# Projection weights of a hybrid attention and mLSTM layer laid out per partition, and three steps moved in the order of its middle stage

## The chip, the cores and the metric

One Trainium2 chip, all 8 cores, one sample of the batch per core, no traffic between the cores. The metric is the device time of the slowest core in microseconds (us).

## The reference

```python
h  = layer_norm(x) * ln_in_g + ln_in_b            # x: 2048 x 1024, and 256 context tokens
u  = h * (1 + scale) + shift                      # shift, scale, gate = silu(c) @ w_ada + b_ada
q_a, kv_a, k_r, z_a, x_m, o_m, z_m = split(u @ w_in)      # 256,128,32,512,512,512,512 columns
# attention group: q from rms_norm(q_a) @ w_qb, k and v from rms_norm(kv_a) @ w_kvb,
#   k_r rotated by row and column angle and shared over 8 heads, 2048 x 2304 softmax
# mLSTM group: conv, silu, headwise q, k, v and gates, chunked scan backward and forward
y  = concat(att * silu(z_a), hb * silu(z_m)) @ w_out      # hb: sigmoid(o_m) * scan, normalised
out = layer_norm(2**0.25 * h + gate * y) * ln_g + ln_b
```

## The kernel before

It is written by hand for the five engines, each with its own instruction list, in three blocks that end with a meeting of all engines. Tokens are held as 18 tiles of 128 (2 of context, 16 latent); features lie on the partitions.

**Front stage** (about the first 121 us on the slowest core). SyncE loads the rows of x; VectorE and GpSimd normalise them, TensorE transposes them, and they are modulated into `uT`. Before that can be done, four loads of `w_ada` (`wadab`, 2 MB of float32 each, turned into bf16 on the way) must arrive. They are issued first on GpSimd's DMA queue (line 254), and behind them on the same queue the two halves of the x_m weights, `wxm`, which the profile names by its tile `rope` (line 256, `w_in` columns in two groups of 256). TensorE's projection (line 383) waits for `d_wxm`, and SyncE's seventh load of x (`load(6)`, line 222) waits for `d_wxm[0]` as well. Later in this stage GpSimd issues the load of `WBa[:, :, 0:416]` (line 302), and copies four groups of 8 columns of k_r within `WBa` so that one matmul gives k_r and its swapped form (line 333).

**Middle stage** (121 to 298 us). 36 chunk steps of the mLSTM scan (18 backward, 18 forward) are woven with a list of 83 projection tasks. The function `plan()` writes the order out for all engines: per chunk n it gives `out n`, `qk n+2`, `scores n+1`, half of the due projection tasks, `state n+1`, and the other half, by a cost per task. The tasks `projA` are for each block b of 512 tokens: `kv` (line 1066, copied out by ScalarE, line 1150), `kr` (rotary part of the key, multiplied with the tables by VectorE, lines 1240 and 1241, into one scratch `rtm`), `q` (two halves), `stk` and `stq` (the mean squares, matmuls at line 1029 over squares that GpSimd makes at line 962), and then VectorE's scaling (lines 1261 and 1267). Tasks g and g+2 share one PSUM bank, so task g waits until task g-2 has been copied out. `state n` (line 1093) multiplies with `Vw`, which GpSimd's `weigh(n)` makes (line 949). In the list of GpSimd the sum of the two rotary products (line 967, into `Kh`) stands directly behind the square of the second half of q, inside `project`, and the next `weigh` behind it. VectorE waits for the sum of the block before (`p_rope`) before it overwrites `rtm`.

The weights of z_a (`WBb`, line 992) are loaded by GpSimd after task 5 and once the rotary tables have arrived; those of o_m (`WBa`, line 995) and z_m (`WBb`, line 998) follow when the buffers are free.

The order of tasks and steps from chunk 8 on is, before:

```
STATE8 OUT8 QK10 SCORES9 22:stq3 23:kr4 STATE9 24:q4.0 OUT9 QK11 SCORES10 25:stk4 26:q4.1
STATE10 27:stq4 28:za OUT10
```

and of GpSimd's list: `sq q1.0, load WBb, sq q1.1, rotary 1, weigh 4, sq kv2, weigh 5` in block 1, and `sq kv4, weigh 9, weigh 10, sq q4.0, sq q4.1, rotary 4, weigh 11` in block 4.

**Attention stage** (298 us to the end). 288 score steps, each with one exponential of 128x1024 on ScalarE (line 1880), the products, the output projection with `wout` (line 1735, loaded by GpSimd in two halves), and the final normalisation.

Of the kernel before, what the change touches and what calls it, by code (L numbers as in the profile page):

```python
# [51 lines left out]
def build_nc():  # L52
# [8 lines left out]
    cc_d = dram("ccT", [128, 8, 2])  # L61
    vecs_d = dram("vecs", [128, NV])
    wada_d = dram("w_ada", [D, 3 * D])
    win_d = dram("w_in", [D, 2464])
    wqb_d = dram("w_qb", [128, 2, 4, 256])
    wkvb_d = dram("w_kvb", [128, 2, 8, 64])
    wout_d = dram("w_out", [D, D])
    wgate_d = dram("w_gate", [128, 12, 16])
    bgate_d = dram("b_gate", [1, 16])
    rows_d = dram("rows", [4, D])  # L70
    rope_d = dram("rope", [2, 32, T_LAT])
    out_d = dram("out", [T_LAT, D], out=True)
    gate_d = nc.dram_tensor("gate_scratch", [D], F32, kind="Internal").ap()
    win_v = win_d.rearrange("(c p) n -> p c n", p=128)

    def sbx(stack, name, shape, dt=F32):
        return stack.enter_context(nc.sbuf_tensor(name, list(shape), dt))
# [106 lines left out]
    d_vecs, d_cc, d_bgb, d_wg, d_wxm = sem("d_vecs"), sem("d_cc"), sem("d_bgb"), sem("d_wg"), [sem("d_wxm%d" % i) for i in range(2)]  # L184
    d_wada = [sem("d_wada%d" % i) for i in range(6)]
    d_xt = [sem("d_xt%d" % i) for i in range(6)]
    d_wba, p_watt = sem("d_wba"), sem("p_watt")
    d_in, p_in, p_pre, v_pre, d_pre = sem("d_in"), sem("p_in"), sem("p_pre"), sem("v_pre"), [sem("d_pre%d" % i) for i in range(2)]
    p_const, p_set, p_bd = sem("p_const"), sem("p_set"), sem("p_bd")
    a_scc, v_bias, v_AB = sem("a_scc"), sem("v_bias"), sem("v_AB")  # L190
# [23 lines left out]
    with nc.Block() as block:  # L214
# [31 lines left out]
        def _(eng):  # L246
            e = Eng(eng)
# [5 lines left out]
            for c in range(4):  # L253
                eng.dma_start(out=wadab[:, 2 * c:2 * c + 2, :], in_=wada_v[:, 2 * c:2 * c + 2, 0:2048]).then_inc(d_wada[c], 16)
            for i in range(2):
                eng.dma_start(out=wxm[:, :, 256 * i:256 * i + 256], in_=win_v[:, :, C_XM + 256 * i:C_XM + 256 * i + 256]).then_inc(d_wxm[i], 16)
            eng.affine_select(out=ident_f[:], in_=ones_f[:], pattern=[[-1, 128]], compare_op=ALU.is_equal,
                              fill=0.0, base=0, channel_multiplier=1).then_inc(p_const, 1)
            e.wait_ge(p_const, 3)
# [39 lines left out]
                                      op0=ALU.add, op1=ALU.mult).then_inc(p_xn, 1)  # L299

            normalise(5)
            eng.dma_start(out=WBa[:, :, 0:416], in_=win_v[:, :, 0:416]).then_inc(d_wba, 16)
            normalise(6)
            e.wait_ge(d_in, 32)
            for t in (gin, bin_):
# [22 lines left out]
            e.wait_ge(t_ring, gno["ada", 0, 0] + 1)  # L328
            for i in range(2):
                eng.dma_start(out=wadag[i], in_=wada_v[:, 4 * i:4 * i + 4, 2048:3072]).then_inc(d_wada[4 + i], 16)  # L330
            e.wait_ge(d_wba, 16)
            for to, fr in SWAP:
                eng.tensor_copy(out=WBa[:, :, 416 + to:424 + to], in_=WBa[:, :, C_KR + fr:C_KR + fr + 8]).then_inc(p_watt, 1)
            plus_shift(0)
            for n in range(1, 4):
                e.wait_ge(v_pre, n)
# [497 lines left out]

    projA = [("kv", 0, 0), ("kr", 0, 0), ("stk", 0, 0), ("kv", 1, 0)]
    for b in range(1, 5):
        projA += [("kr", b, 0), ("q", b, 0), ("stk", b, 0), ("q", b, 1)]
        if b < 4:
            projA.append(("kv", b + 1, 0))
        projA.append(("stq", b, 0))  # L840
        if b == 1:
            projA.append(("row", 0, 0))
# [80 lines left out]
    with nc.Block() as block:  # L923
# [15 lines left out]
        @block.gpsimd  # L939
        def _(eng):  # L940
            e = Eng(eng)

            def weigh(n):
                dd, ti = chunks[n]
                e.wait_ge(a_tab, 4)
                if n >= 2:
                    e.wait_ge(t_u, n - 1)
                    e.wait_ge(t_num, nlat[n - 2])
                eng.tensor_tensor(out=Vw[n % 2][:, :, 0:129], in0=Vtm[:, ti, :, 0:129],  # L949
                                  in1=wt[:, dd, ti, :].unsqueeze(2).to_broadcast([128, 4, 129]), op=ALU.mult).then_inc(p_vw, 1)  # L950

            def project(g):
                kind, b, f = projs[g]
                t0, N = BLOCKS[b]
                if kind in ("kv", "q"):
                    c = 2 if kind == "kv" else f
                    e.wait_ge(a_pj, pfree[g][1])
                    if kind == "kv" and b >= 1:
                        e.wait_ge(t_pj, pno["stk", b - 1, 0] + 1)
                    if kind == "q" and b >= 2:  # L960
                        e.wait_ge(t_pj, pno["stq", b - 1, 0] + 1)
                    eng.tensor_tensor(out=sq[:, c, 0:N], in0=raw_of(c, b)[:, 0:N], in1=raw_of(c, b)[:, 0:N], op=ALU.mult).then_inc(p_sq, 1)
                    if kind == "q" and f == 1:
                        e.wait_ge(v_rope, b)
                        e.wait_ge(v_pj, pfree[pno["kr", b, 0]][1])
                        e.wait_ge(p_sq, n_sq("q", b))
                        eng.tensor_tensor(out=Kh[0][64:96, t0:t0 + N], in0=rtm[0][64:96, :], in1=rtm[1][64:96, :], op=ALU.add).then_inc(p_rope, 1)
                        e.wait_ge(p_rope, b)

            def attention_weights(i):  # L970

                e.wait_ge(v_nrm, n_q(4))
                if i == 0:
                    eng.memset(rope2[0:64, :], 1.0).then_inc(p_one, 1)
                if i == 0:
                    eng.dma_start(out=wkv[:], in_=wkvb_d).then_inc(d_wkv, 16)
                else:
                    eng.dma_start(out=wq[:], in_=wqb_d).then_inc(d_wq, 16)

            for what, n in plan():  # L980
                if what == "state":
                    if 0 < n < NC - 1:
                        weigh(n + 1)
                elif what == "proj":
                    if n == 3:
                        weigh(0)
                        weigh(1)
                    project(n)
                    if n == 5:
                        for a in range(2):  # L990
                            e.wait_ge(d_rope[a], 16)
                        eng.dma_start(out=WBb[:], in_=win_v[:, :, C_ZA:C_ZA + 512]).then_inc(d_watt, 16)
                    if n == len(projA) + 2:
                        e.wait_ge(t_pj, len(projA))
                        eng.dma_start(out=WBa[:], in_=win_v[:, :, C_OM:C_OM + 512]).then_inc(d_wom, 16)
                    if n == len(projA) + len(projB) + 1:
                        e.wait_ge(t_pj, len(projA) + len(projB))
                        eng.dma_start(out=WBb[:], in_=win_v[:, :, C_ZM:C_ZM + 512]).then_inc(d_wzm, 16)
                    if n - len(projA) in (4, 6):
                        attention_weights((n - len(projA) - 4) // 2)  # L1000

        @block.tensor
        def _(eng):
# [10 lines left out]
            def project(g):  # L1014
# [39 lines left out]
                    return  # L1054
                if kind == "kr":
                    e.wait_ge(d_wba, 16)
                    e.wait_ge(p_watt, 4)
# [519 lines left out]
    with nc.Block() as block:  # L1577
# [82 lines left out]
        def _(eng):  # L1660
# [54 lines left out]
            for what, n, *k in PO:  # L1715
# [8 lines left out]
                elif what == "row":  # L1724
                    e.wait_ge(d_brow, 16)
                    eng.tensor_scalar(out=brow, in0=brow, scalar1=ALPHA, scalar2=1.0, op0=ALU.mult, op1=ALU.mult).then_inc(p_row, 1)
                elif what == "res1":
                    residual(n, 1)
                elif what == "res2":
                    residual(n, 2)  # L1730
                elif what == "res3":
                    residual(n, 3)
                elif what == "wout":
                    e.wait_ge(d_ka[n], 32)
                    eng.dma_start(out=wout[:, 4 * n:4 * n + 4, :], in_=wout_d.rearrange("(c p) n -> p c n", p=128)[:, 4 * n:4 * n + 4, :]).then_inc(d_wout[n], 16)
# [339 lines left out]
def make_in_maps(inp, ncores=8):  # L2075
# [25 lines left out]
    return maps
# [14 lines left out]
```

## Time and profile before

| | us |
|---|---|
| median of 3 runs | 606.25 (605.81 to 670.96) |
| the profiled execution | 605.89 |
| its span, slowest core (core 0) | 603.4 |
| span of core 1, the shortest of the eight | 596.3 |
| outside the span | 2.5 |

The span is the time from the first to the last instruction of a core. "idle before" in square brackets is how long an engine did nothing ahead of a row, and what ended that. PEclk is the granted clock of TensorE as a share of its full 2.4 GHz. The figures of the stages are read on core 0; where another core is read, the row's heading says so.

### The profile page before, as it was taken

Reading aid. Unit: us, or ns where it says so; the run is one execution under the profiler, and the core shown is the slowest. Engines: PE = TensorE matmul, PEld = TensorE weight load, DVE = VectorE, ACT = ScalarE, POOL = GpSimd, SP = SyncE. Lnnn points to the kernel's source line nnn. Section 1 sums busy time; section 2 is a strip of 40 time slices with the busy share of each in tenths; the row PEclk is TensorE's granted clock in tenths of the full one; section 3 lists DMA queues with packets and bytes.
Section 4 is the critical chain, followed back from the end, with each engine's and each line's share of the span. In section 5 each row is a group of like instructions: output and inputs, shape, how many; then the busy total and the mean of one; then the engine's idle time right before and its main releaser. Section 6 shows DMA issues by size and latency. Waiting matters only on the chain.

```text
span 603.3 us, 16457 instructions; the slowest of 8 cores (596.3 to 603.4 us)
## 1 busy us (share of the span) xinstructions
PE 537.9 (89%) x5531; PEld 317.3 (53%) x5531; DVE 432.5 (72%) x1154; ACT 447.4 (74%) x667; POOL 292.2 (48%) x307
## 2 busy tenths in 40 slices
PE   0289899888979999999899999999999999999985
PEld 0155455654546555655466655655555555555542
DVE  1655777457886647678687756777878887787786
ACT  2055666646766656666599999999999999999963
POOL 5000378834655232222023568766667666666614
PEclk9969899978999999999999999999999999999998
DMA  8999773814006440000156721211242222112123
GB/s 168 214 158 236 214 124 47 234 36 71 1 2 102 87 70 3 1 2 1 37 107 145 143 97 48 71 38 53 90 142 72 71 73 81 53 45 72 36 71 139
DMA packets 33664, 52.11 MB, mean 86 GB/s; under 512 B 2696, under 2 KB 24208, under 8 KB 33456
## 3 DMA queue, kind: packets, MB, share of 16 engines
q1 hardware_dynamic: 23712, 36.80, 20.4%
q0 software_dynamic: 9872, 14.27, 15.8%
q8 instruction: 46, 0.75, 0.5%
q14 instruction: 34, 0.28, 0.2%
HBM read 51.16 MB, written 10.49 MB: 102 GB/s over the span
## 4 chain that ended last, share of the span: by engine, by line
PE 36%; ACT 10%; issue 2%; DVE 2%; DVEq 0%; ACTq 0%
PE pair L1808 15%; ACT PT L1880 9%; PE pair L1832 9%; PE pair L1824 8%; PE pair L1785 2%; PE pair L1768 1%; PE pair L1764 0%; DVE uT L2038 0%; DVE uT L1938 0%; DVE Qh L1929 0%; DVE st6o L2030 0%; DVEq L1577 0%; ACTq L36 0%; DVE rope L2038 0%; ACT L1874 0%
## 5 line engine op out<-in xcount | busy, mean ns | idle before, releaser
L1880 ACT ACTIVATE PT<-pair 128x1024 bf16<-128x1024 f32 x245 | 236.8, 1036 | 4.7 <-PE pair L1808 3.6
L1808 PE MATMUL pair<-Qh,Kn 128*128 128x512 bf16 x432 | 128.3, 378 | 3.1 <-ACT PT L1880 1.6
L1824 PEld LDWEIGHTS pair<-VA,PT 128*128 128x128 bf16 x1960 | 87.2, 97 | 45.0 <-issue 0.7
L1824 PE MATMUL pair<-VA,PT 128*128 128x65 bf16 x1960 | 95.3, 193 | 0.0
L949 POOL TENSOR_TENSOR Vw<-Vtm,wt 128x516 bf16<-128x516 bf16 x36 | 37.8, 1053 | 76.5 <-PE pair L1103 71.3
L1832 PE MATMUL pair<-wout,ycatT 128*128 128x512 bf16 x256 | 71.1, 379 | 0.0
L1183 ACT ACTIVATE Cs<-Cst,Et 128x129 bf16<-128x129 f32 x128 | 40.8, 394 | 8.9 <-DVE Cst L1287 8.8
L1880 ACT ACTIVATE wkv<-pair 128x1024 bf16<-128x1024 f32 x43 | 44.8, 1042 | 0.9 <-PE pair L1808 0.4
L1287 DVE SCALAR_TENSOR_TENSOR Cst<-Cst,Et,pair 128x129 f32<-128x129 f32 x136 | 38.1, 342 | 10.3 <-PE pair L1093 10.2
L1808 PE MATMUL pair<-Qh,Kh 128*128 128x512 bf16 x144 | 42.6, 378 | 2.2 <-PEq L923 1.1
L1808 PEld LDWEIGHTS pair<-Qh,Kn 128*128 128x128 bf16 x432 | 32.5, 97 | 22.3 <-issue 6.1
L1066 PE MATMUL pair<-uT,WBa 128*128 128x512 bf16 (+1 forms) x144 | 34.9, 389 | 2.2 <-PEq L214 0.8
L383 PE MATMUL pair<-uT,rope 128*128 128x512 bf16 (+1 forms) x160 | 33.7, 370 | 3.4 <-ACT Vtm L539 1.8
L1929 DVE TENSOR_TENSOR Qh<-pair,rope 128x512 bf16<-128x512 f32 x30 | 20.6, 687 | 16.3 <-PE pair L1785 16.0
L1052 PE MATMUL pair<-WBb,uT 128*128 128x512 bf16 x128 | 31.7, 393 | 0.0
L1066 PE MATMUL pair<-uT,WBb 128*128 128x512 bf16 x128 | 30.2, 379 | 1.3 <-DVE Qh L1253 1.3
L1052 PE MATMUL pair<-WBa,uT 128*128 128x512 bf16 x128 | 30.2, 379 | 1.2 <-ACT uT L1162 1.2
L1683 POOL TENSOR_TENSOR ycatT<-uT 128x512 bf16<-128x512 f32 x16 | 18.9, 1179 | 24.1 <-DVE uT L1938 24.1
L1832 PEld LDWEIGHTS pair<-wout,ycatT 128*128 128x128 bf16 x256 | 21.5, 97 | 16.2 <-issue 0.6
L383 PEld LDWEIGHTS pair<-uT,rope 128*128 128x128 bf16 x160 | 15.9, 100 | 20.6 <-issue 7.1
L282 POOL TENSOR_SCALAR stats<-stats 128x2 f32<-128x2 f32 x2 | 0.4, 192 | 50.1 <-DVE stats L623 50.1
L1955 DVE TENSOR_TENSOR Ot<-tri_f,ycatT 128x256 bf16<-128x256 f32 x32 | 21.7, 677 | 3.3
(289 smaller groups left out, 1155.6 us busy)
## 6 DMA issues: line engine op xcount, KB each, us to landing
ycatT<-w_ada POOLq DMA_DIRECT2D x6, 1024.0 KB, 22.1
extra<-x SPq DMA_DIRECT2D x6, 512.0 KB, 9.6
Kh<-x SPq DMA_DIRECT2D x6, 512.0 KB, 10.9
out<-uT SPq DMA_DIRECT2D x12, 256.0 KB, 2.5
uT<-x SPq DMA_DIRECT2D x10, 256.0 KB, 3.4
out<-xcT SPq DMA_DIRECT2D x10, 256.0 KB, 2.4
qnT<-x SPq DMA_DIRECT2D x4, 512.0 KB, 6.7
WBb<-w_in POOLq DMA_DIRECT2D x2, 1024.0 KB, 10.0
```

What stands on the lines that cost most here:

```text
L383: m = eng.matmul(bk[:, 0:N], lhsT=wxm[:, k, f * 128:(f + 1) * 128], rhs=uT[:, k, t0:t0 + N], start=(k == 0), stop=(k == 7))
L949: eng.tensor_tensor(out=Vw[n % 2][:, :, 0:129], in0=Vtm[:, ti, :, 0:129], in1=wt[:, dd, ti, :].unsqueeze(2).to_broadcast([128, 4, 129]), o ...
L1052: m = eng.matmul(bk[:], lhsT=uT[:, k, t0 + f * 128:t0 + f * 128 + 128], rhs=W[:, k, :], start=(k == 0), stop=(k == 7))
L1066: m = eng.matmul(bk[:, 0:N], lhsT=W[:, k, :], rhs=uT[:, k, t0:t0 + N], start=(k == 0), stop=(k == 7))
L1183: m = eng.activation(out=Cs[(n + 1) % 2][:, h, 0:129], in_=Cst[:, h, 0:129], func=AF.Copy, scale=Et[:, dd, ti, h:h + 1])
L1287: m = eng.scalar_tensor_tensor(out=Cst[:, h, 0:129], in0=Cst[:, h, 0:129], scalar=Et[:, dd, ti, h:h + 1], in1=pupd[:, h, 0:129], op0=ALU.m ...
L1808: m = eng.matmul(SC[pair_no(g)][:, 512 * k:512 * k + 512], lhsT=KA[hp][a][:, kt * 128:kt * 128 + 128], rhs=Qh[a], start=True, stop=True)
L1824: m = eng.matmul(ACC[:, t, 0:65], lhsT=PT[slot_no(g)][:, k, 128 * t:128 * t + 128], rhs=VA[:, kt, 2 * hp + a, 0:65], start=(kt == 0 and t ...
L1832: m = eng.matmul(bk, lhsT=ycatT[:, k, j * 128:j * 128 + 128], rhs=wout[:, k, 512 * hf:512 * hf + 512], start=(k == 4 and j < 12), stop=(k ...
L1880: eng.activation(out=PT[slot_no(g)].rearrange("p k t -> p (k t)"), in_=SC[pair_no(g)][:], func=AF.Exp, scale=ATT_SCALE).then_inc(a_exp, 1)
L1929: m = eng.tensor_tensor(out=Qh[a], in0=bk, in1=rope2[:, qs], op=ALU.mult)
L1955: eng.tensor_tensor(out=Ot[:, :, 64 * a:64 * a + 64], in0=On, in1=z, op=ALU.mult).then_inc(v_end, 1)
```

## The change

The host puts the columns of `w_in` that one load takes together, in one run for each partition, in this order: the first 416 columns with a swapped copy of the 32 k_r columns behind them (448), x_m in two groups of 256, z_a, o_m and z_m (512 each). `w_out` gets the same form; `w_ada` stays as it is. The four copies on GpSimd and the wait for them go. The load of the z_a weights is issued first in the middle stage, without a wait. In block 4 the `kr` task comes behind both halves of `q`. GpSimd's rotary sum leaves `project` and becomes a step of its own, `rotary`, after the next `weigh` once its block's `kr` and second `q` are done. The order becomes

```
STATE8 OUT8 QK10 SCORES9 22:stq3 23:q4.0 STATE9 24:stk4 25:q4.1 OUT9 QK11 SCORES10 26:kr4
27:stq4 STATE10 28:za OUT10
```

and GpSimd's list: `load WBb, ..., sq q1.0, sq q1.1, weigh 4, rotary 1, sq kv2, weigh 5` in block 1, and `sq kv4, weigh 9, rotary 3, sq q4.0, weigh 10, sq q4.1, weigh 11, rotary 4` in blocks 3 and 4. Sources and destinations of the loads in bytes per run:

| load | read in runs of, before | after | written in runs of |
|---|---|---|---|
| wxm, two | 1 KB | 8 KB | 512 B |
| first columns | 1.6 KB | 14 KB | 832 B, then 896 B |
| z_a, o_m, z_m | 2 KB | 16 KB | 8 KB |
| w_out, two | 4 KB | 16 KB | 8 KB |

```diff
-    win_v = win_d.rearrange("(c p) n -> p c n", p=128)
+    AT_X, AT_ZA, AT_OM, AT_ZM = 3584, 7680, 11776, 15872
+
+    def win_v(at, n):
+        return win_d[:, at:at + 8 * n].rearrange("p (c n) -> p c n", n=n)
...
-                eng.dma_start(out=wxm[:, :, 256 * i:256 * i + 256], in_=win_v[:, :, C_XM + 256 * i:C_XM + 256 * i + 256]).then_inc(d_wxm[i], 16)
+                eng.dma_start(out=wxm[:, :, 256 * i:256 * i + 256], in_=win_v(AT_X + 2048 * i, 256)).then_inc(d_wxm[i], 16)
...
-            eng.dma_start(out=WBa[:, :, 0:416], in_=win_v[:, :, 0:416]).then_inc(d_wba, 16)
+            eng.dma_start(out=WBa[:, :, 0:448], in_=win_v(0, 448)).then_inc(d_wba, 16)
...
-            e.wait_ge(d_wba, 16)
-            for to, fr in SWAP:
-                eng.tensor_copy(out=WBa[:, :, 416 + to:424 + to], in_=WBa[:, :, C_KR + fr:C_KR + fr + 8]).then_inc(p_watt, 1)
...
-        projA += [("kr", b, 0), ("q", b, 0), ("stk", b, 0), ("q", b, 1)]
         if b < 4:
-            projA.append(("kv", b + 1, 0))
+            projA += [("kr", b, 0), ("q", b, 0), ("stk", b, 0), ("q", b, 1), ("kv", b + 1, 0)]
+        else:
+            projA += [("q", b, 0), ("stk", b, 0), ("q", b, 1), ("kr", b, 0)]
         projA.append(("stq", b, 0))
...
-                    if kind == "q" and f == 1:
-                        e.wait_ge(v_rope, b)
-                        e.wait_ge(v_pj, pfree[pno["kr", b, 0]][1])
-                        e.wait_ge(p_sq, n_sq("q", b))
-                        eng.tensor_tensor(out=Kh[0][64:96, t0:t0 + N], in0=rtm[0][64:96, :], in1=rtm[1][64:96, :], op=ALU.add).then_inc(p_rope, 1)
-                        e.wait_ge(p_rope, b)
+
+            def rotary(b, weighed):
+                t0, N = BLOCKS[b]
+                e.wait_ge(p_vw, weighed)
+                e.wait_ge(v_rope, b)
+                e.wait_ge(v_pj, pfree[pno["kr", b, 0]][1])
+                e.wait_ge(p_sq, n_sq("q", b))
+                eng.tensor_tensor(out=Kh[0][64:96, t0:t0 + N], in0=rtm[0][64:96, :], in1=rtm[1][64:96, :], op=ALU.add).then_inc(p_rope, 1)
+                e.wait_ge(p_rope, b)
...
+            eng.dma_start(out=WBb[:], in_=win_v(AT_ZA, 512)).then_inc(d_watt, 16)
+            summed = 0
             for what, n in plan():
                 if what == "state":
                     if 0 < n < NC - 1:
                         weigh(n + 1)
+                    if summed < 4 and pno["kr", summed + 1, 0] < done and pno["q", summed + 1, 1] < done:
+                        summed += 1
+                        rotary(summed, n + 2)
...
-                    if n == 5:
-                        for a in range(2):
-                            e.wait_ge(d_rope[a], 16)
-                        eng.dma_start(out=WBb[:], in_=win_v[:, :, C_ZA:C_ZA + 512]).then_inc(d_watt, 16)
```

## Rows read from the trace of the kernel before

**Rows 1.** Windows of core 0: us, busy times, PEclk, DMA share, GB/s

```profile
40.00:60.00 20.00, 15.98 (x108) 8.23 (x107) 7.38 (x22) 7.23 (x13) 0.19 (x1) 0.85 1.01 216
298.00:603.00 305.00, 285.09 (x3358) 170.74 (x3419) 236.77 (x606) 285.19 (x313) 180.17 (x180) 0.99 0.29 83
```

**Rows 2.** Waits of the middle stage: who waited, for whom, us, times, longest

```profile
PE pair L1029 <- POOL wq L962: 2.9, 1, 2.9
PE pair L1093 <- POOL Vw L949: 1.9, 1, 1.9
```

**Rows 3.** Timeline of block 1 on core 0: start, us, instruction [idle before]

```profile
139.98 1.46 POOL L962 TENSOR_TENSOR wq<-Qh 128x512 bf16<-128x512 f32 x1 [1.78 <-ACT Qh L1150]
141.58 1.26 POOL L967 TENSOR_TENSOR Kh<-Kh 32x512 bf16<-32x512 f32 x1
143.10 1.06 POOL L949 TENSOR_TENSOR Vw<-Vtm,wt 128x516 bf16<-128x516 bf16 x1 [0.27 <-POOL Kh L967]
144.41 0.40 PE L1093 MATMUL pair<-Vw,Ktm 128*128 128x129 bf16 x4 [1.92 <-POOL Vw L949]
```

**Rows 4.** Windows around both stalls, core 0

```profile
144.00:149.00 5.00, 4.37 (x28) 2.58 (x30) 3.24 (x8) 1.59 (x5) 2.17 (x3) 0.66 0.47 78
179.00:184.00 5.00, 4.73 (x27) 2.44 (x29) 2.07 (x4) 3.37 (x7) 2.84 (x3) 0.66 0.00 0
```

**Rows 5.** The same stretches, core 1

```profile
140.00:145.00 5.00, 4.21 (x35) 2.58 (x36) 3.50 (x8) 2.39 (x6) 2.55 (x3) 1.00 0.30 50
173.00:178.00 5.00, 4.36 (x33) 2.50 (x34) 3.61 (x10) 3.51 (x7) 4.39 (x5) 1.00 0.02 3
```

**Rows 6.** Timeline of block 4, core 1

```profile
166.03 0.63 ACT L1156 ACTIVATE wkv<-wkv 128x512 f32<-128x512 f32 x1
166.09 1.89 PE L1066 MATMUL pair<-uT,WBa 128*128 128x512 bf16 x8
166.20 0.69 DVE L1240 TENSOR_TENSOR Kh<-pair,extra 32x512 f32<-32x512 f32 x1 [0.21 <-PE pair L1066]
...
171.74 0.58 ACT L1150 ACTIVATE rope<-pair 128x512 f32<-128x512 f32 x1
...
173.64 0.59 PE L1029 MATMUL pair<-wq,onesq 128*128 128x512 bf16 x2 [2.58 <-POOL wq L962]
...
175.80 0.22 PE L1102 MATMUL pair<-Vw,S0m 128*128 128x129 bf16 x1
```

**Rows 7.** Timeline of blocks 1 and 3, core 0: what stands near the moved steps

```profile
133.70 0.69 DVE L1240 TENSOR_TENSOR Kh<-pair,extra 32x512 f32<-32x512 f32 x1 [0.57 <-PE pair L1066]
...
162.31 0.38 PE L1029 MATMUL pair<-wq,onesk 128*128 128x512 bf16 x1 [0.66 <-DVE Kh L1241]
```

**Rows 8.** DMA queue of GpSimd, 37 to 40 us, then 43 to 47: packets, MB, share

```profile
q0 software_dynamic: 132, 0.54, 105.1%
...
q0 software_dynamic: 1131, 0.57, 123.4%
```

**Rows 9.** Timeline of the front stage, core 0

```profile
47.35 10.85 PE L383 MATMUL pair<-uT,rope 128*128 128x256 bf16 x63 [1.29 <-DVE uT L646]
...
57.96 1.28 DVE L618 BATCH_NORM_STATS2 st<-qnT 128x6 f32<-128x512 f32 x2 [2.92 <-DMA qnT<-x]
...
60.02 0.82 PE L397 MATMUL pair<-xmT,dcw 128*128 128x256 bf16 x6 [1.49 <-DVE xmT L717]
```

**Rows 10.** GpSimd around the four copies, core 0

```profile
99.70 0.76 POOL L333 COPY WBa<-WBa 128x64 bf16<-128x64 bf16 x4
...
104.29 2.78 POOL L312 TENSOR_TENSOR extra<-extra,ycatT 128x1024 f32<-128x1024 f32 x1 [1.51 <-DVE extra L661]
```

**Rows 11.** DMA in 103 to 113 us, core 0: GB/s in 40 slices

```profile
GB/s 205 180 123 180 188 147 139 98 131 131 115 98 82 82 115 90 172 156 131 115 238 295 279 369 246 344 279 303 295 336 230 205 246 197 238 238 180 229 213 197
```

**Rows 12.** DMA issues on core 0: tile and source, KB each, us to landing

```profile
WBb<-w_in POOLq DMA_DIRECT2D x2, 1024.0 KB, 9.2
...
extra<-rope SPq DMA_DIRECT2D x2, 256.0 KB, 3.7
```

More of the change, by code:

```diff
@@ L63, in build_nc @@
     wada_d = dram("w_ada", [D, 3 * D])
-    win_d = dram("w_in", [D, 2464])
+    win_d = dram("w_in", [128, 8 * 2496])
     wqb_d = dram("w_qb", [128, 2, 4, 256])
     wkvb_d = dram("w_kvb", [128, 2, 8, 64])
-    wout_d = dram("w_out", [D, D])
+    wout_d = dram("w_out", [128, 8, D])
     wgate_d = dram("w_gate", [128, 12, 16])
@@ L153, in build_nc @@
     RING = bank_of[0:4]
-    SWAP = ((0, 8), (8, 0), (16, 24), (24, 16))
     def ntile(j):
@@ L186, in build_nc @@
     d_xt = [sem("d_xt%d" % i) for i in range(6)]
-    d_wba, p_watt = sem("d_wba"), sem("p_watt")
+    d_wba = sem("d_wba")
     d_in, p_in, p_pre, v_pre, d_pre = sem("d_in"), sem("p_in"), sem("p_pre"), sem("v_pre"), [sem("d_pre%d" % i) for i in range(2)]
@@ L988, in _ @@
                     project(n)
-                    if n == 5:
-                        for a in range(2):
-                            e.wait_ge(d_rope[a], 16)
-                        eng.dma_start(out=WBb[:], in_=win_v[:, :, C_ZA:C_ZA + 512]).then_inc(d_watt, 16)
+                    done = n + 1
                     if n == len(projA) + 2:
                         e.wait_ge(t_pj, len(projA))
-                        eng.dma_start(out=WBa[:], in_=win_v[:, :, C_OM:C_OM + 512]).then_inc(d_wom, 16)
+                        eng.dma_start(out=WBa[:], in_=win_v(AT_OM, 512)).then_inc(d_wom, 16)
                     if n == len(projA) + len(projB) + 1:
                         e.wait_ge(t_pj, len(projA) + len(projB))
-                        eng.dma_start(out=WBb[:], in_=win_v[:, :, C_ZM:C_ZM + 512]).then_inc(d_wzm, 16)
+                        eng.dma_start(out=WBb[:], in_=win_v(AT_ZM, 512)).then_inc(d_wzm, 16)
                     if n - len(projA) in (4, 6):
@@ L1056, in project @@
                     e.wait_ge(d_wba, 16)
-                    e.wait_ge(p_watt, 4)
                     W = WBa[:, :, 320:448]
@@ L1734, in _ @@
                     e.wait_ge(d_ka[n], 32)
-                    eng.dma_start(out=wout[:, 4 * n:4 * n + 4, :], in_=wout_d.rearrange("(c p) n -> p c n", p=128)[:, 4 * n:4 * n + 4, :]).then_inc(d_wout[n], 16)
+                    eng.dma_start(out=wout[:, 4 * n:4 * n + 4, :], in_=wout_d[:, 4 * n:4 * n + 4, :]).then_inc(d_wout[n], 16)
                 elif what == "ors":
@@ L2089, in make_in_maps @@
     w_kvb = np.ascontiguousarray(inp["w_kvb"][0].astype(np.float32).reshape(128, 8, 2, 64).transpose(0, 2, 1, 3))
+    win = inp["w_in"][0].astype(np.float32).reshape(8, 128, 2464).transpose(1, 0, 2)
+    first = np.concatenate([win[:, :, 0:416], win[:, :, C_KR + swap]], axis=2)
+    w_in = np.ascontiguousarray(np.concatenate([p.reshape(128, -1) for p in (first, win[:, :, C_XM:C_XM + 256], win[:, :, C_XM + 256:C_XM + 512],
+        win[:, :, C_ZA:C_ZA + 512], win[:, :, C_OM:C_OM + 512], win[:, :, C_ZM:C_ZM + 512])], axis=1))
+    w_out = np.ascontiguousarray(inp["w_out"][0].astype(np.float32).reshape(8, 128, 1024).transpose(1, 0, 2))
     maps = []
@@ L2095, in make_in_maps @@
             x=np.ascontiguousarray(inp["x"][b]), ctx=np.ascontiguousarray(inp["ctx"][b]), ccT=ccT, vecs=vecs,
-            w_ada=np.ascontiguousarray(inp["w_ada"][0]), w_in=np.ascontiguousarray(inp["w_in"][0]),
+            w_ada=np.ascontiguousarray(inp["w_ada"][0]), w_in=w_in,
             w_qb=w_qb, w_kvb=w_kvb,
-            w_out=np.ascontiguousarray(inp["w_out"][0]), w_gate=np.ascontiguousarray(inp["w_gate"][0].reshape(12, 128, 16).transpose(1, 0, 2)),
+            w_out=w_out, w_gate=np.ascontiguousarray(inp["w_gate"][0].reshape(12, 128, 16).transpose(1, 0, 2)),
             b_gate=np.ascontiguousarray(inp["b_gate"][0].reshape(1, 16)),
```

## The prediction

> **What bounds the kernel now.** I read the spans of the cores first, then the windows by stage, the waits of the middle stage, and its timeline. From 298 us on ScalarE is busy 285.2 of 305 us [rows 1] with the exponentials. The change puts nothing there but another source order for the load of `wout`, which ScalarE does not wait for. So the attention stage keeps its 305 us, and the time can only change by the moment at which it starts. In the two earlier stages two things set that moment.
>
> In the middle stage TensorE is the engine that runs nearly without a gap, but the waits show two long ones: 1.92 us for `Vw` and 2.91 us for a square on `wq`, both made by GpSimd [rows 2]. The first is at 142.5 us: GpSimd finishes the square of q1.1 at 141.44, then does the rotary sum (1.26 us), then the `Vw` that TensorE needs, which ends at 144.16 [rows 3]. The second is at 176.4 us: `stq4` needs the square of q4.1, which comes late because ScalarE's copy of q4.1 does. On core 1 the same gap is 2.58 us [rows 6].
>
> Behind both gaps core 0 shows a granted clock of 0.66 over 5 us [rows 4]. The clock has two levels, full (2.4 GHz) and half, so 0.66 is 3.4 us at half, and as TensorE is busy almost throughout, each costs 0.34 x 5 = 1.7 us. Core 1 has the same gaps (its windows begin with the restart) and keeps 1.00 after both [rows 5]. It ends 7.1 us before core 0: 3.4 of these are the two drops, and the rest lies ahead of 121 us, where core 0 shows 0.85 from 40 to 60 us [rows 1]. So the slowest core is slow by its clock, and the metric is that core.
>
> In the front stage the projection starts at 47.35, when the first half of `wxm` has landed, and VectorE waits at 57.96 for a row of x (2.92 us) that was asked for only after `wxm` landed; TensorE waits for VectorE shortly after, at 60.02 [rows 9].
>
> **The change part by part.**
>
> *Rotary 1 behind the weigh.* GpSimd then makes `Vw` 4 right after 141.44: it ends at 142.5, and with the 0.25 us that lies between 144.16 and TensorE's 144.41 [rows 3] `state 4` starts at 142.8 instead of 144.41. Gain 1.6 us. Nothing behind it takes that back: the rotary sum then runs at 142.6 to 143.9, the square of kv2 follows at 144.0 and `weigh 5` ends at 146.1, as before; its user, `state 5`, stands behind two whole projection tasks (3.8 us from 142.8 on) and is not held. A gap of 0.3 us is left of 1.92.
>
> *Rotary 2 behind the weigh.* Here the old place was free. The new one ends the sum at about 160.6 (the square of kv3, `weigh 7` and the sum in a row), and VectorE's `kr3`, which can begin at 160.5 now, must wait for it; TensorE waits for VectorE there already, 0.66 us at 162.31 [rows 7]. A loss of 0.3 us, between 0 and 0.6. Rotary 3 and 4 have no such neighbour, since `kr4` comes later now.
>
> *Block 4 reordered.* I walk through it in core 1's times, where the clock is full. `q4.0` takes the place of `kr4` and ends at 166.1. ScalarE is in its exponential until 166.66 [rows 6], copies q4.0 until 167.3, and `q4.1`, which needs that bank, starts at 167.5: a new gap of 0.9 us. It runs 1.9 us, to 169.4; `out 9`, `qk` and `scores` take until 170.4, and `kr4` runs to 172.3. Meanwhile ScalarE copies q4.1 at 170.0 to 170.6 (its 0.58 us from [rows 6]), GpSimd squares it by 171.8, and `stq4` finds it ready at 172.3: the gap of 2.58 us is gone. `state 10` and then `za` follow, but `za` needs the bank of `kr4`, and VectorE's two products (0.69 and 0.70 us) and what stands ahead of them end at about 173.3. `za` starts at 173.5 and `out 10` at 175.3, where it is at 175.80 now [rows 6]. Gain 0.5 us: most of the 2.58 comes back as gaps of 0.9 and 0.4. From both sides: 2.6 us if ScalarE and VectorE are quicker than I lay out, and -0.5 if each is one instruction later.
>
> *The clock.* The gaps that came before the two drops were 1.9 and 2.9 us; gaps of 0.3 to 0.7 us elsewhere in the stage had none. I take it that the drops on the slow cores go: gain 2 x 1.7 = 3.4 us, bounds 0 and 3.4 in this stage.
>
> *Layout of `wxm`.* Before its half arrives GpSimd's queue moves the `w_ada` runs, 132 packets of 4 KB, at 0.54 MB in 3 us = 180 GB/s written; `wxm` itself goes as 1131 packets of 512 B at 0.57 MB in 4 us = 143 GB/s [rows 8]. Only the reading side gets longer; the destination is still in pieces of 512 B. If packets follow the shorter side, nothing changes. If it goes at 180, the 1.05 MB take 5.8 us instead of 7.3: the first half lands 0.75 us sooner, the second 1.5, and the rows of x with them, so the front gains 0.75 to 1.5 us. I take 0.5, near the unchanged end, as the row that counts packets by 512 B is about the side that stays. Against it stands the Trainium skill (DMA: Bandwidth & Descriptors, Specifications): from 512 B on a transfer is at line rate, so runs of 1 KB had nothing to gain. By it this term would be 0 and the sum 0.5 us higher; the two rates above, 143 and 180, speak against it, as both kinds of run lie at or above 512 B.
>
> *The other loads.* The four copies (0.76 us) are followed by an idle 1.51 us of GpSimd that VectorE ends [rows 10]: gain 0. First columns, o_m, z_m and w_out land long before use: 0. The z_a weights now load beside the rotary tables. The tables are issued at the start of the stage, 121 us, and needed at 133.70 [rows 7]; even behind the whole load (9.2 us) and with their own 3.7 [rows 12] they would land at 133.9, 0.2 us late: loss 0 to 0.2, I take 0, since both queues are served at once. GpSimd waits for ScalarE at that time, so the issue (0.96 us) is free, and it leaves the busy block 1, where it stood in an idle stretch: 0.
>
> **Sum.** 1.6 - 0.3 + 0.5 + 3.4 + 0.5 = 5.7 us for the slowest cores. 605.89 of the profiled execution (span 603.4 and 2.5 around it) gives 600.2; it is 0.36 below the median of the runs, so the median goes from 606.25 to 600.5.
>
> **Rivals.**
>
> *A, the clock drops stay or move.* The new gap of 0.9 and the one of 0.4 behind it, or what rotary 2 adds to its 0.66, are followed by half clock on one core of eight, and that is enough. For it: the same gap has a drop behind it on some cores and none on others, so the length of a gap alone doesn't decide. Then the gain is 1.6 - 0.3 + 0.5 + 0.5 = 2.3 us: 604.0.
>
> *B, the front gives more.* `wxm` at the rate of `w_ada` and the rows of x with it (1.5 us instead of 0.5), and with shorter gaps in the front less of core 0's half clock between 40 and 60 us (0.15 x 20 = 3.0 us lost at most, some 2.5 of them with TensorE at work, which is busy 16 of the 20 us [rows 1]). 600.5 - 1.0 - 2.5 = 597.0.
>
> *C, the change does nothing that counts.* TensorE's gaps are filled by the next late engine (ScalarE's copies, VectorE's chain of `Cst`) and the clock stays as it is: 605.5 to 606.3. Against it: in block 1 no other input of `state 4` is late.
>
> *D, slower.* One mechanism: reading 8 KB in one run for eight short writes makes the queue slower. The lowest rate in a stretch where this queue carries the load is 82 GB/s [rows 11]. At that rate the 1.05 MB of `wxm` take 12.8 us instead of 7.3, the second half and the rows of x behind it are 5.5 us later, and with the drops gone the rest gains 5.2: +0.3; with the drops kept (1.8) it is 606.25 + 3.7 = 610. It decides from about 85 GB/s downwards. Against it: every row at longer runs is at a higher rate.
>
> **How the numbers follow.** The forecast, 600.5, has 0.5; A 0.24; B 0.13; C 0.08; D 0.05. The range reaches from B's 597 a little down, for block 4's better bound, to C's edge: 596.0 to 605.3, with D and most of C outside. A measurement of this kernel tells about 2% (12 us) from no change. Faster than 594.1 needs B and both better bounds together: 0.03. Slower than 618.4 needs more than D: 0.01. Within 2%: 0.96.
>
> **What would show it.** In the trace after: the wait of line 1093 for `Vw` 0.3 us instead of 1.92; that of line 1029 for `wq` under 0.3, with a new wait of about 0.9 of `q4.1` for ScalarE's copy, and one of 0.4 of the first `za`; TensorE's clock at 1.00 in both stretches on all cores; `wxm` landing at most 0.8 us sooner; the attention stage unchanged at 304 to 305 us. I am wrong if the attention stage changes by over 1 us, if the middle stage is not at least 1.5 us shorter on every core, or if the front moves by over 2 us either way.

## The result, and the profile after

The changed kernel takes 603.2 us (median of 6 runs, 602.7 to 603.8), the kernel before 605.9 beside it; ratio 0.9951, interval 0.9939 to 0.9964. So it is faster by 0.5%, 2.7 us where 5.7 were forecast. 603.2 lies in the range (596.0 to 605.3) and nearer to rival A's 604.0 than to the forecast's 600.5, but not for A's reason. Runs like the 670.96 us of the kernel before, in which the cores of one die show a lower granted clock (0.84 in one of 660.97 us), are left out of all ratios.

The windows of core 0 behind the two places of [rows 4] show the full clock now. Columns: the stretch, us, TensorE busy (matmuls), PEclk, DMA share, GB/s.

```profile
142.00:147.00 5.00, 4.11 (x34) 1.00 0.02 4
177.00:182.00 5.00, 3.57 (x29) 1.00 0.01 3
```

No core of the changed kernel shows half clock between the first state task (125.6 to 129.4 us) and the end of the middle stage; the half clock at the border of the front and middle stages, over by 127 us, is there in both kernels. So the clock did what was forecast, and the moved steps did not. One distance tells both: from the first state task of the middle stage to the load of `Kn` by which the attention stage begins. First core 1 of the kernel before, which had no half clock on this way:

```profile
125.88 0.40 PE L1093 MATMUL pair<-Vw,Ktm 128*128 128x129 bf16 x4
...
291.66 0.51 SPq L1598 DMA_DIRECT2D Kn<-Kh  x1
```

Then core 2 of the changed kernel:

```profile
126.75 0.40 PE L1098 MATMUL pair<-Vw,Ktm 128*128 128x129 bf16 x4
...
293.64 0.51 SPq L1603 DMA_DIRECT2D Kn<-Kh  x1
```

That is 165.8 us before and 166.9 after. This distance, called D below, repeats to 0.1 us. Before, it was 165.8 on cores 1, 4 and 7 and 169.1 to 169.2 on the five others, which have both half-clock stretches; after, it is 166.9 on all eight. The clock gave the slow cores 3.3 us, and the moved steps took 1.1 us from every core. The attention stage kept its 305 us.

Where the 1.1 us went is in TensorE's waits of core 2, changed kernel, 121 to 185 us (who waited, for whom, us in total, times, longest):

```profile
PE pair L1035 <- DVE Kh L1246: 2.5, 2, 1.7
PE pair L1058 <- DVE Kh L1246: 1.6, 1, 1.6
PE pair L1107 <- DVE S0m L1280: 1.2, 2, 0.6
PE pair L1071 <- ACT rope L1155: 1.0, 2, 0.7
...
PE pair L1071 <- ACT wkv L1159: 0.6, 1, 0.6
...
PE pair L1098 <- POOL Vw L950: 0.2, 1, 0.2
```

Both GpSimd waits of [rows 2] are gone but for 0.2 us; VectorE and ScalarE have taken their place. Block 1 shows how (timeline of core 2, changed kernel: start, us, instruction, idle before it):

```profile
138.65 1.04 POOL L950 TENSOR_TENSOR Vw<-Vtm,wt 128x516 bf16<-128x516 bf16 x1
...
139.95 0.40 PE L1098 MATMUL pair<-Vw,Ktm 128*128 128x129 bf16 x4 [0.20 <-POOL Vw L950]
140.02 1.26 POOL L971 TENSOR_TENSOR Kh<-Kh 32x512 bf16<-32x512 f32 x1 [0.33 <-POOL Vw L950]
...
140.98 1.89 PE L1071 MATMUL pair<-uT,WBa 128*128 128x512 bf16 x8 [0.63 <-ACT wkv L1159]
141.55 1.04 POOL L963 TENSOR_TENSOR wq<-rope 128x512 bf16<-128x512 f32 x1 [0.27 <-POOL Kh L971]
141.73 1.42 DVE L1272 SCALAR_TENSOR_TENSOR qnT<-raw,vecs_sb,wkv 128x512 bf16<-128x512 f32 x1
...
142.55 1.50 POOL L950 TENSOR_TENSOR Vw<-Vtm,wt 128x516 bf16<-128x516 bf16 x1
...
143.06 1.53 DVE L1272 SCALAR_TENSOR_TENSOR qnT<-Qh,vecs_sb,wkv 128x512 bf16<-128x512 f32 x1
...
144.62 0.69 DVE L1245 TENSOR_TENSOR Kh<-pair,extra 32x512 f32<-32x512 f32 x1
...
146.37 0.38 PE L1035 MATMUL pair<-wq,onesk 128*128 128x512 bf16 x1 [0.88 <-DVE Kh L1246]
```

The same steps of the kernel before, on core 1:

```profile
140.79 0.40 PE L1093 MATMUL pair<-Vw,Ktm 128*128 128x129 bf16 x4 [1.92 <-POOL Vw L949]
...
141.49 1.06 POOL L949 TENSOR_TENSOR Vw<-Vtm,wt 128x516 bf16<-128x516 bf16 x1
...
142.48 0.74 DVE L1267 SCALAR_TENSOR_TENSOR qnT<-raw,vecs_sb,wkv 128x512 bf16<-128x512 f32 x1
...
143.14 0.75 DVE L1267 SCALAR_TENSOR_TENSOR qnT<-Qh,vecs_sb,wkv 128x512 bf16<-128x512 f32 x1
```

Before, GpSimd did its sum and `weigh 4` ahead of `state 4`, the square and `weigh 5` behind them, and was through at 142.55, just when VectorE began to normalise q: 0.74 and 0.75 us. Now the sum stands behind `weigh 4`, so the square and `weigh 5` run beside that normalising: 1.42 and 1.53 us, and `Vw` itself 1.50 instead of 1.06. VectorE's products of `kr2` come 1.5 us later against `state 4`, and `stk2` waits 0.88 us for them. `kr2` has waited 0.63 before that, as ScalarE's copy of kv2 must free its bank. `state 4` starts 1.72 us sooner, and 0.63 + 0.88 of it is back within 6 us.

Blocks 2 and 4, same core:

```profile
153.36 1.05 POOL L950 TENSOR_TENSOR Vw<-Vtm,wt 128x516 bf16<-128x516 bf16 x1
153.47 3.16 DVE L1272 SCALAR_TENSOR_TENSOR qnT<-rope,vecs_sb,wkv 128x512 bf16<-128x512 f32 x2
...
154.73 1.35 POOL L971 TENSOR_TENSOR Kh<-Kh 32x512 bf16<-32x512 f32 x1 [0.33 <-POOL Vw L950]
...
158.48 0.38 PE L1035 MATMUL pair<-wq,onesk 128*128 128x512 bf16 x1 [1.66 <-DVE Kh L1246]
...
168.75 1.89 PE L1071 MATMUL pair<-uT,WBa 128*128 128x512 bf16 x8 [0.72 <-ACT rope L1155]
...
171.37 1.89 PE L1071 MATMUL pair<-uT,WBa 128*128 128x512 bf16 x8
...
173.18 0.68 DVE L1280 TENSOR_TENSOR S0m<-pair,tri_b 128x512 bf16<-128x512 f32 x1
...
173.89 0.69 DVE L1245 TENSOR_TENSOR Kh<-pair,extra 32x512 f32<-32x512 f32 x1
...
174.61 0.69 DVE L1246 TENSOR_TENSOR Kh<-pair,extra 32x512 f32<-32x512 f32 x1
...
175.56 1.89 PE L1058 MATMUL pair<-WBb,uT 128*128 128x512 bf16 x8 [1.63 <-DVE Kh L1246]
...
180.94 0.22 PE L1107 MATMUL pair<-Vw,S0m 128*128 128x129 bf16 x1 [0.64 <-DVE S0m L1280]
```

In block 2 the two instructions that normalise q2 take 3.16 us with rotary sum 2 beside them; on core 1 of the kernel before the same pair takes 2.15. The last row above is `out 11`; the second one here is the same step of the kernel before.

```profile
153.01 2.15 DVE L1267 SCALAR_TENSOR_TENSOR qnT<-rope,vecs_sb,wkv 128x512 bf16<-128x512 f32 x2
...
178.99 0.22 PE L1102 MATMUL pair<-Vw,S0m 128*128 128x129 bf16 x1 [0.17 <-issue]
```

The wait of `stk3` is 1.66 instead of 0.66 [rows 7]: the same 1.0 us. In block 4 the second projection waits 0.72 for ScalarE (0.9 was forecast), and the first z_a matmul 1.63 for VectorE, where 0.4 was forecast: `kr4` ends at 173.26, VectorE is in the masking of the scores until 173.86, and only then come its two products. VectorE stays late behind that: `out 11` waits 0.64 us for the next masking, where it waited 0.17 before.

### The profile page after: what moved, and what is told of

Its sections match the earlier page's. It is cut to its first block and busy times, and to the rows that moved or that the text cites. A ratio compares the mean times of both kernels' runs of the same rounds, so it can differ in the third digit from the quotient of the medians.

```text
span 601.1 us, 16362 instructions; the slowest of 8 cores (597.3 to 601.1 us)
## 1 busy us (share of the span) xinstructions
PE 525.7 (87%) x5440; PEld 316.1 (53%) x5531; DVE 434.1 (72%) x1154; ACT 447.4 (74%) x667; POOL 291.9 (49%) x303
## 3 DMA queue, kind: packets, MB, share of 16 engines
q0 software_dynamic: 6416, 14.34, 15.3%
## 5 line engine op out<-in xcount | busy, mean ns | idle before, releaser
L1813 PE MATMUL pair<-Qh,Kn 128*128 128x512 bf16 x406 | 122.7, 378 | 5.1 <-ACT PT L1885 2.0
L1837 PE MATMUL pair<-wout,ycatT 128*128 128x512 bf16 x236 | 66.3, 379 | 0.8
L1813 PE MATMUL pair<-Qh,Kh 128*128 128x512 bf16 x134 | 40.4, 378 | 3.3 <-ACT PT L1885 1.4
L1071 PE MATMUL pair<-uT,WBa 128*128 128x512 bf16 (+1 forms) x140 | 33.3, 383 | 3.6 <-ACT rope L1155 1.0
L1058 PE MATMUL pair<-WBb,uT 128*128 128x512 bf16 x122 | 29.4, 379 | 2.1 <-DVE Kh L1246 1.8
```

The costliest lines, as they stand in the source:

```text
L1058: m = eng.matmul(bk[:], lhsT=uT[:, k, t0 + f * 128:t0 + f * 128 + 128], rhs=W[:, k, :], start=(k == 0), stop=(k == 7))
L1071: m = eng.matmul(bk[:, 0:N], lhsT=W[:, k, :], rhs=uT[:, k, t0:t0 + N], start=(k == 0), stop=(k == 7))
L1813: m = eng.matmul(SC[pair_no(g)][:, 512 * k:512 * k + 512], lhsT=KA[hp][a][:, kt * 128:kt * 128 + 128], rhs=Qh[a], start=True, stop=True)
L1837: m = eng.matmul(bk, lhsT=ycatT[:, k, j * 128:j * 128 + 128], rhs=wout[:, k, 512 * hf:512 * hf + 512], start=(k == 4 and j < 12), stop=(k ...
```

## The experiments

All are held against the kernel before on the same chip. "Half clock" is that of the middle stage, on how many of 8 cores behind the wait for `Vw` and behind that for the square of q4.1. D is as above.

| kernel | ratio, interval | D without half clock | D with | half clock |
|---|---|---|---|---|
| layout alone | 1.0001 (0.9984 to 1.0018) | 165.8 | 169.1 to 169.2 | 7, 7 |
| order alone | 0.9967 (0.9953 to 0.9981) | 166.9 | none | 0, 0 |
| before, both waits filled | 0.9924 (0.9899 to 0.9949) | 165.6 to 165.7 | none | 0, 0 |
| `kr4` late alone | 0.9990 (0.9972 to 1.0008) | none | 168.7 to 168.8 | 8, 0 |
| sum 1 alone | 0.9934 (0.9917 to 0.9951) | 165.5 | 166.8 to 166.9 | 0, 2 |
| all four sums | 0.9984 (0.9968 to 0.9999) | 166.9 | 168.4 to 168.6 | 0, 4 |
| sum 1, square's wait filled | 0.9923 (0.9904 to 0.9942) | 165.4 | none | 0, 0 |
| before, filled, border too | 0.9933 (0.9915 to 0.9951) | 165.8 | none | 0, 0 |
| changed, sum 2 back | 0.9945 (0.9930 to 0.9961) | 165.9 to 166.0 | none | 0, 0 |
| before, waits half filled | 0.9929 (0.9912 to 0.9945) | 165.6 to 165.7 | none | 0, 0 |
| changed kernel again | 0.9963 (0.9950 to 0.9976) | 166.9 | none | 0, 0 |

**Layout alone.** The changed kernel with every moved step put back, and without the four copies.

> The new layouts of the weights alone, every step in its old order. Theory T (the change gained by two half-clock stretches that no longer come, 1.7 us each, less some 0.6 us that its moved steps lost): the middle stage stays as it was, 175.0 us on cores without the drops and 177.7 on those with them, the front stage moves by 0.4 us at most, and the time is 605.5 to 605.9 (ratio 0.9993 to 1). Theory L (the gain came from the layout): 603.2, ratio 0.9955, with the x projection 2 to 3 us earlier. The prediction's own term for the layout was 0.5 us.

Ratio 1.0001: the layout gave nothing that can be told. D is that of the kernel before, at either clock. The x projection starts on average at 45.4 us with the new layout here, and at 45.1 with the old one in the next kernel.

**Order alone.** The kernel before, its layout and copies, with the moved steps.

> All moved steps, on the old layout of the weights. Theory T: the middle stage as with the whole change, 175.4 to 176.0 us on every core, and 603.2 to 603.6 (ratio 0.9955 to 0.9962). Theory L: 605.9 or slower, since only the layout gained. The prediction's own sum without its layout term: 5.2 us less, 600.7.

D is 166.9 on all cores and the ratio 0.9967: the whole result, within the intervals, is the order's. Theory L falls.

**Filled waits.** Nothing is moved. TensorE does matmuls whose result is not used, in its two waits; none of the kernel's computation is left out.

```diff
+FILL = (8, 10)
...
+                    for _ in range(FILL[1] if kind == "stq" and b == 4 else 0):
+                        eng.matmul(bk, lhsT=ident_b[:], rhs=xcT[:, 0, 0:512], start=True, stop=True)
...
-                e.wait_ge(p_vw, n + 1)
                 e.wait_ge(v_st, n)
+                for _ in range(FILL[0] if n == 4 else 0):
+                    eng.matmul(bank_of[6], lhsT=ident_b[:], rhs=xcT[:, 0, 0:512], start=True, stop=True)
+                e.wait_ge(p_vw, n + 1)
```

> The kernel before with nothing moved; 8 idle-time matmuls are put ahead of state 4's wait for Vw and 10 ahead of the stq4 task's wait for the square, so that TensorE works where it stood. Theory T (half clock comes behind TensorE's standing still): no half clock behind the two places on any core, the middle stage 175.0 us on all eight, as on the cores that had no drop, and 605.9 - 2.7 = 603.2, or 602.6 at best as the moved steps' loss of 0.6 is not paid. Theory W (the gain was the GpSimd waits themselves; the clock follows something else): 605.9, or up to 1 us slower, with the half clock still there on five cores.

Timeline of core 0, TensorE at the two places:

```profile
138.14 1.90 PE L1095 MATMUL pair<-xcT,ident_b 128*128 128x512 bf16 x8
140.02 0.39 PE L1098 MATMUL pair<-Vw,Ktm 128*128 128x129 bf16 x4
...
170.71 2.10 PE L1029 MATMUL pair<-xcT,ident_b 128*128 128x512 bf16 x9 [0.41 <-ACT rope L1159]
172.88 0.59 PE L1032 MATMUL pair<-wq,onesq 128*128 128x512 bf16 x2
```

And its windows behind the first and the second:

```profile
139.00:144.00 5.00, 4.95 (x38) 1.00 0.97 126
...
175.00:180.00 5.00, 4.78 (x49) 1.00 0.27 22
```

`state 4` and `stq4` are no sooner than before, yet D is 165.6 to 165.7 on all eight cores and the ratio is 0.9924. That is the test of the clock: half clock comes with TensorE's standing still, and it alone is worth 3.4 us of D. Theory W falls.

**`kr4` late alone**, on the new layouts; the sums and the z_a load as before.

```diff
+        else:
+            projA += [("q", b, 0), ("stk", b, 0), ("q", b, 1), ("kr", b, 0)]
```

> The new layouts and kr4 behind q4.1; rotary sums and the z_a load where they were. The gap of 2.6 us of stq4 goes, the one of 1.9 us of state 4 stays. Theory T: on cores without drops the stage from 121 us stays at 175.0 to 175.3 us, because q4.1 waits 0.7 for ScalarE and the first z_a matmul 1.6 for VectorE; on the others one of two drops is left, 176.8; the time 604.2 to 604.6. The prediction's steps: gaps of 0.9 and 0.4, stage 174.5 on cores without drops, 603.9 or less. If drops follow any gap (rival A): 605.4 to 606.

Windows of core 3, behind the wait for `Vw`, then behind `stq4`; and its timeline in block 4:

```profile
140.00:145.00 5.00, 5.00 (x29) 0.66 0.00 0
174.00:179.00 5.00, 4.40 (x33) 1.00 0.02 5
```

```profile
176.21 2.19 DVE L1269 SCALAR_TENSOR_TENSOR qnT<-rope,vecs_sb,wkv 128x512 bf16<-128x512 f32 x2
...
180.77 0.22 PE L1104 MATMUL pair<-Vw,S0m 128*128 128x129 bf16 x1 [1.42 <-DVE S0m L1277]
```

One stretch is left, as expected, on all cores. But D less this stretch (1.7) is 167.1: 1.3 us over 165.8, where theory T had at most 0.3 and the prediction a gain. Without the sums moved, GpSimd's sum 4 waits for the late products of `kr4`, and the next two `Vw` stand behind it. TensorE does not wait for them, but VectorE's normalising of q4 now runs beside them and takes 2.19 us, where it takes 1.41 in the changed kernel, and the masking behind it comes late: `out 11` waits 1.42 us instead of 0.17. That is the 1.3 us, and neither reading had it.

**Sum 1 alone** behind its weigh, with the new layouts and the early z_a load. Sums 2 to 4 go back into `project`.

```diff
-                    if summed < 4 and pno["kr", summed + 1, 0] < done and pno["q", summed + 1, 1] < done:
+                    if summed < 1 and pno["kr", summed + 1, 0] < done and pno["q", summed + 1, 1] < done:
...
```

> The new layouts, the early z_a load and rotary sum 1 alone behind the weigh; block 4 and the other sums in the old order. Measured from the first state task to the first Kn of the attention stage, where the kernel before takes 165.8 us on a core without half clock and 169.1 with two stretches of it. Theory T: the wait for Vw falls from 1.9 to 0.2, but kr2 then waits 0.6 for ScalarE and stk2 0.9 for VectorE, so 165.6 to 165.8 on a core without half clock; the half clock behind state 4 goes on all cores, the one behind stq4 stays where it comes, so 167.3 to 167.5 there; 1.7 us off the time of before, ratio 0.997. The prediction's steps: 165.8 - 1.6 = 164.2 without half clock.

The waits of core 5 (125 to 185 us):

```profile
PE pair L1040 <- POOL wq L962: 2.6, 1, 2.6
PE pair L1040 <- DVE Kh L1251: 1.6, 2, 0.9
...
PE pair L1076 <- ACT wkv L1164: 0.6, 1, 0.6
...
PE pair L1103 <- POOL Vw L949: 0.2, 1, 0.2
```

The wait for `Vw` fell by 1.7 us and D by 0.3. The half clock behind `state 4` is gone; that behind `stq4`, after an unchanged wait, is there on two cores only. Window of core 5 around the end of that wait:

```profile
172.00:177.00 5.00, 2.98 (x8) 0.66 0.01 2
```

**All four sums** behind their weighs, on the new layouts; `kr4` and the z_a load in their old places.

> The new layouts and all four rotary sums behind the weighs, kr4 in its old place. Theory T: rotary 2 makes stk3 wait 1.7 instead of 0.7 us for VectorE's kr3, so 1.0 us more than rotary sum 1 alone: 166.6 to 166.8 us without half clock, 168.3 to 168.5 with the one stretch behind stq4; ratio 0.9985. The prediction's step: rotary 2 costs 0.3 us. A rival: rotary 3 and 4 cost as rotary 2 does when kr4 stays ahead of q4.0, then 1 to 2 us more.

D is 166.9 without half clock, 1.4 over sum 1 alone: 1.0 at `stk3` as expected, and 0.5 at `stq4`, whose wait for the square grew from 2.6 to 3.1 us. So sums 3 and 4 cost too, if less than the rival said. The changed kernel, with `kr4` late and the z_a load early besides, has the same D of 166.9: what these two give on top is the half clock that four cores have here and none there.

**Changed kernel with sum 2 back** behind the square of q2.1.

> The whole change, but with rotary sum 2 where it was, behind the square of q2.1. From the first state task to the first Kn the changed kernel takes 166.9 us, sum 1 alone 165.5. Theory T (sum 2 in its new place costs 1.0 us at stk3): the wait of stk3 for VectorE falls from 1.66 back to 0.7 us, 165.9 to 166.0 us on all eight cores, no half clock in the stage; 0.9 us faster than the changed kernel. Rival (the loss is kr4's, whose q4.1 and z_a matmuls wait 0.7 and 1.6 us): 166.7 to 166.9.

D is 165.9 to 166.0 on all cores. The 1.0 us of sum 2 is shown; `kr4` late with sums 3 and 4 adds 0.45 to the 165.5 of sum 1 alone. It does so in one place: `out 10` comes 49.6 us behind the first state task in both kernels, and `out 11` 53.2 instead of 52.8, as it waits 0.64 instead of 0.17 us.

**Sum 1 and a filled wait** for the square; and **half the fills** (4 and 5 matmuls) in the kernel before.

> As rotary sum 1 alone, with 10 matmuls of idle time ahead of stq4's wait. Theory T: no half clock in the stage on any core, 165.5 to 165.7 us on all eight, which is what the kernel before with idle-time matmuls in both places takes (165.65): 600.0 on the chip of that run, ratio 0.992 to 0.993; moving the sum gains nothing over filling the wait. If the moved sum is worth its 1.6 us once the clock is out of the way, 164.1 and a ratio of 0.990.

> The kernel before with 4 idle-time matmuls (0.9 us) instead of 8 in the wait for Vw and 5 (1.1 us) instead of 10 in that for the square; about 1.0 and 1.5 us of each wait are left. Theory T (a whole wait of 1.9 or 2.6 us brings the half clock, waits of up to 1.7 us had none in the changed kernel): no half clock in the stage, 165.6 to 165.7 us on all cores, ratio 0.992 to 0.993. If each place needs its wait filled whole: half clock stays on most cores, 167.3 to 169.

D is 165.4 for the one, and 165.6 to 165.7 for the other, with no half clock in either. Of the two waits the half fills leave this (core 1):

```profile
PE pair L1032 <- POOL wq L963: 1.1, 1, 1.1
PE pair L1098 <- POOL Vw L950: 0.8, 1, 0.8
```

Four and five matmuls do what eight and ten do. Moving sum 1 besides is worth 0.3 us of D, which the ratios (0.9923, 0.9924, 0.9929) can't tell apart.

**The border of the stages filled too**, 4 matmuls behind the gate columns and 5 ahead of the tables.

> The kernel before with idle-time matmuls in both places of the middle stage, and 4 more behind the gate columns at the end of the front stage and 5 ahead of the wait of the tables. All cores have 6.8 us of half clock at the border of the two stages, 3.4 us lost. If TensorE's waits at the border (0.4, 0.8 and 0.5 to 1.3 us) bring it, it goes or gets shorter: up to 3.4 us more than filling the middle alone, less 0.9 us if the fill behind the gate columns delays the first projection; 597.5 to 599, ratio 0.988 to 0.990. If it is the 128 small matmuls of two columns that bring it, the half clock stays and the time is 0 to 0.9 us longer than with the two fills: ratio 0.9925 to 0.994.

Core 2 at the border, first with the two fills of the middle stage only, then with these too, and core 4 with these:

```profile
118.00:128.00 10.00, 8.31 (x66) 0.66 0.33 103
```

```profile
114.00:124.00 10.00, 8.24 (x105) 0.83 0.50 161
...
114.00:124.00 10.00, 8.10 (x110) 1.00 0.39 117
```

Half clock there went from 6.8 us on every core of the filled kernel to none on two, 3.4 on five and 6.8 on one. But from the first gate matmul to the first state task it takes 10.8 us instead of 11.0 (mean of eight cores). The fills take back what the clock gives: the first projection starts 3.1 us behind the first gate matmul instead of 2.5 (core 0). Ratio 0.9933, no better. Whether a cheaper place exists there is open.

**The changed kernel again**, beside the half fills.

> The changed kernel again, on the chip of the other runs, so that the fills can be held against it: 166.9 us from the first state task to the first Kn on all cores; ratio 0.995 to 0.997 where full or half fills give 0.992 to 0.993. If the gain of the fills came from the chip of that day, both have the same ratio.

Ratio 0.9963 beside 0.9929, and their intervals don't meet: filling half of two waits is worth more than the change, on one chip and against the same runs of before.

## Why the prediction was right in its range and wrong in its sum

- **What bounds it: right.** The two waits, the half clock behind them, and the slow cores as the metric. Putting matmuls into the waits took the half clock away on all 8 cores.
- **Clock, +3.4: right.** D with and without the two stretches differs by 3.35. It is the only term that came out whole, and nearly all that the change gave. The reason given for it was weaker: gaps of up to 0.7 us had been seen without half clock, and 0.9 was forecast. The waits that came were 1.63 and 1.66 us; that these bring no half clock was luck.
- **Sum 1, +1.6: wrong.** The wait fell as forecast, to 0.2. The step that failed is "Nothing behind it takes that back": it followed `state 5` and not the next two users of TensorE's banks. ScalarE and VectorE were the next late, with 0.63 and 0.88 us. Measured alone: 0.3.
- **Sum 2, -0.3: mis-sized, and for another reason.** I had VectorE wait for the sum. In the trace the sum ends at 156.08 and VectorE is only through with normalising q2 at 156.6, as the sum runs beside it and the two instructions take 1.0 us longer. Measured: 0.95, outside my 0 to 0.6.
- **Block 4, +0.5: wrong.** With sums 3 and 4 it costs 0.45, at the lower bound: 0 up to `out 10`, to which the prediction walked, and the rest in the masking that `out 11` waits for, which it did not look at. The gap for q4.1 was right (0.72 for 0.9). The one ahead of `za` was not: I ended `kr4` at 172.3 and its two products, 0.69 and 0.70, at 173.3, which is sooner than they can even run, and left out the score masking ahead of them. With masking until 0.6 behind `kr4`, 1.4 of products and 0.25 until TensorE starts, as the rows above have them, it is about 1.5.
- **Layout of `wxm`, +0.5: not found.** GpSimd's queue in 43 to 47 us of core 0 moves 1234 packets in the changed kernel, still 0.5 KB each:

```profile
q0 software_dynamic: 1234, 0.62, 126.9%
```

  Packets are cut by the shorter side here, the case in which by the prediction nothing changes, and which it then gave 0.5 us. It also misread its row: [rows 9] has TensorE wait 1.29 us for VectorE's `uT` ahead of the projection, not for a load, and so it is on six others of the eight cores (0.2 to 1.2 us; on core 7 there is no wait), so `wxm` sooner would not have started it sooner. Over the whole run this queue went from 9872 packets to 6416, all from loads that nobody waits for. One of them is z_a's, 1040 packets of 1 KB before and 144 with the layout alone (the queue's count in 125 to 150 us); it landed 8.1 to 11.7 us behind its issue before and 7.6 to 10.7 after, over the eight cores. The Trainium skill (DMA: Bandwidth & Descriptors, Specifications) puts the least transfer for line rate at 512 B, which would have given 0 for this term, and the result agrees; as the pieces of `wxm` stayed at 512 B on the writing side, its load does not test that rule itself.
- **z_a load, copies, other loads, 0:** nothing speaks against it; the early load was not tried alone.
- **The attention stage:** unchanged, as forecast.

The sum for D should have been 3.35 + 0.3 - 0.95 - 0.45 = 2.25 instead of 5.2. The time fell by 2.2 to 3.0 us in the two comparisons, so this accounts for it. Rival A had 604.0 by keeping the clock loss and the moved steps' gain; both halves were the wrong way round. Rival C was right in its first half, that TensorE's gaps are filled by the next late engine: ScalarE's copies and VectorE did that, and what the prediction held against it, that no other input of `state 4` is late, looked one task too short. Its second half, that the clock stays, was wrong. Rivals B and D have nothing for them. By the prediction's own test, a middle stage at least 1.5 us shorter on every core, its steps failed: on cores 1, 4 and 7 the stage became longer.

One remainder is open. The fills gained 4.3 to 4.7 us in time where D gives 3.5 on the slow cores. 3.5 lies within the intervals of both fills of the kernel before (3.1 to 6.1 us and 3.3 to 5.3), so this may be noise. If it is not, the rest lies ahead of the first state task, which begins between 123.95 and 127.69 us on the eight cores of the filled kernel; it was not isolated.

## What to carry to other kernels

Ahead of moving a step out of a wait, look at the clock behind the wait: where half clock follows, the waiting time may be the smaller part of the bill, and a few matmuls of no use in the wait took the bill away here without moving anything. A step moved between two engines' tasks should be followed by what it now runs beside, and past two or three more users of each bank; here 1.7 us of waiting taken away left a gain of 0.3. If this kernel is changed further: keep the old order, or sum 1 alone moved, and fill.

## What the runs showed of the hardware

- The same wait brings half clock on some cores and not on others. Behind the 1.92 us wait for `Vw` it came on 5, 7 and 8 of 8 cores in three kernels; behind the 2.6 us wait for the square on 5 and 7, on the same cores as behind the first wait. With the first wait gone it came on 2 behind 2.6 us, and on 4 behind 3.1 us (all four sums), so a longer wait is no surer sign. Waits of up to 1.66 us behind the first state task of the changed kernel had none behind them, on any core (two cores list 1.84, with one matmul fewer on record).
- VectorE's normalising of q (two operands in SBUF) takes 0.74 us alone and 1.42 to 1.53 beside GpSimd's square and `Vw`, and `Vw` went from 1.06 to 1.50 us in the same moment; a pair takes 3.16 us with `Vw` and the sum beside it, 2.15 with `Vw` only. By the Trainium skill (SBUF — State Buffer, Who interferes with whom) a VectorE instruction with two SBUF inputs contends with a GpSimd instruction that reads SBUF, and the ports that the two share are an exclusive lock. The rows of block 1 agree with taking turns, nearly: if behind the square, which ends at 142.59, each instruction took its time alone (0.74, 1.06, 0.74), they would end at 143.33, 144.39 and 145.13. They end at 143.15, 144.05 and 144.59, so each step is 0.16 to 0.20 us shorter. With 0.18 us off each step, an estimate from these rows, block 2 comes out as well: sum 2 at 156.05 and the pair at 156.61, where the trace has 156.08 and 156.63. A run with these two kept apart and nothing else changed was not made, so the collision is read from traces only.
